# A decoder block on eight cores: the state-space loop reordered, modulation chunks moved into attention

### Which function is being tuned?

```python
def s5_mixer(u, ...):                      # state space, 64 groups of 16 channels, 64 complex states
    abar = exp(a * dt)                     # written with mag, cos, sin
    bu = einsum('bsgc,gpc->bsgp', uf, bb)
    st = associative_scan(combine, (abar, bu), axis=1)
    y = einsum('bsgp,gcp->bsgc', st, c) + d_skip * uf
    vg = gelu(y)
    return vg * sigmoid(vg @ w_glu + b_glu)

mod = silu(c) @ w_mod + b_mod              # six rows of 2048: sh1, sc1, gt1, sh2, sc2, gt2
h = rmsnorm(x, g_mix) * (1.0 + sc1) + sh1
u, q, k, v = split(h @ w_in)
y_ssm = s5_mixer(u, ...)
y_att = dilated_attention(q, k, v, positions)   # three dilations, weighted by their lse
y = concatenate([rmsnorm(y_ssm), rmsnorm(y_att)])
x = x + gt1 * (y @ w_out)
h = rmsnorm(x, g_ffn) * (1.0 + sc2) + sh2
x = x + gt2 * ((silu(h @ w_gate) * (h @ w_up)) @ w_down)
return rmsnorm(x, g_final)
```

### What was edited?

Three parts. In stage one the three small state-space tables are loaded right after `c`, and ScalarE computes their exponential after the two sines of the rotary tables. Six chunks move to steps 3 to 23 of attention, and the load of the second half of V's weights, which uses the same buffer, moves from step 8 to step 23. The state-space loop is reordered: `v_in` and the scan of the next round stand ahead of `y_all` of this one, transposes and sines two rounds ahead; `ctab` has three buffers; `uT`, `T01`, `rotc`, `rots` and `mgt` have two; GpSimd issues the reads of `Ush` in place of SyncE; three chunks stay in the loop, two of them in rounds 1 and 4.

```diff
-        MOD_STEP = {s: (s - 35) // 4 for s in range(35, 60, 4)}
+        MOD_STEP = {s: n for n, s in enumerate([*range(3, 24, 4), *range(35, 60, 4)])}
...
             sp.dma_start(out=cs[:], in_=c_l[:, :]).then_inc(h_cs, 16)
+            for dst, src in ((sre, s_re_l), (sim, s_im_l), (sdt, s_dt_l)):
+                sp.dma_start(out=dst, in_=src[:, :]).then_inc(t_in, 16)
             sp.dma_start(out=posi, in_=pos[0:1, :].partition_broadcast(128)).then_inc(a_pos, 16)
...
             sp.dma_start(out=shsc, in_=b_mod[0:1, 0:4096].partition_broadcast(128)).then_inc(h_bias, 16)
-            for dst, src in ((sre, s_re_l), (sim, s_im_l), (sdt, s_dt_l)):
-                sp.dma_start(out=dst, in_=src[:, :]).then_inc(t_in, 16)
...
-                if h == 2 and i == 0:
-                    pool.wait_ge(a_proj, turn_no["v", 0, 15] + 1)
-                    pool.dma_start(out=wv[:], in_=wiv[:, :, 3584:4096]).then_inc(a_wv, 16)
...
+            pool.wait_ge(a_proj, turn_no["v", 0, 15] + 1)
+            mod_load(pool, 0)
             for s in range(64):
...
                 if s == 33:
                     pool.wait_ge(a_proj, turn_no["v", 1, 15] + 1)
-                    mod_load(pool, 0)
-                if s in MOD_STEP:
+                    mod_load(pool, 6)
+                if s == 23:
+                    pool.wait_ge(g_mm, 6)
+                    pool.dma_start(out=wv[:], in_=wiv[:, :, 3584:4096]).then_inc(a_wv, 16)
+                elif s in MOD_STEP:
                     mod_load(pool, MOD_STEP[s] + 1)
...
-            act.wait_ge(t_in, 48)
-            act.activation(out=sdt, in_=sdt, func=AF.Exp).then_inc(t_act, 1)
             act.wait_ge(a_ang, 1)
             act.activation(out=sinT[:], in_=sinT[:], func=AF.Sin).then_inc(a_sin, 1)
             act.wait_ge(a_ang, 2)
             act.activation(out=cosT[:], in_=cosT[:], func=AF.Sin).then_inc(a_sin, 1)
+            act.wait_ge(t_in, 48)
+            act.activation(out=sdt, in_=sdt, func=AF.Exp).then_inc(t_act, 1)
...
+        MOD_ROUND = {1: 14, 4: 15}
...
             for ct in range(8):
+                if ct < 6:
+                    u_write(ct + 2)
                 if ct < 7:
-                    u_read(ct + 1)
-                if ct < 6:
-                    tab_in(ct + 2)
+                    t_in(ct + 1)
+                if ct < 5:
+                    tab_in(ct + 3)
+                if ct in MOD_ROUND:
+                    mod_store(sp, MOD_ROUND[ct])
                 sp.wait_ge(m_gelu, ct + 1)
...
-                if ct < 7:
-                    t_in(ct + 1)
-                mod_store(sp, 8 + ct)
-                if ct < 6:
-                    mod_bias(sp, 10 + ct)
-                if ct < 6:
-                    u_write(ct + 2)
...
             for ct in range(8):
                 if ct < 6:
-                    u_proj(ct + 2, range(2))
-                mod(ct + 1)
-                y_all(ct)
-                if ct < 7:
-                    g_turn(ct + 1)
-                    lags(ct + 1)
-                if ct < 6:
-                    u_proj(ct + 2, range(2, 4))
+                    u_proj(ct + 2, range(1))
+                if ct == 6:
+                    lags(7)
                 if ct < 7:
                     v_in(ct + 1)
+                if ct < 6:
+                    u_proj(ct + 2, range(1, 4))
+                    lags(ct + 1)
+                    if ct in MOD_ROUND:
+                        mod(MOD_ROUND[ct], ct + 2)
+                    g_turn(ct + 2)
+                y_all(ct)
```

More of the change, by code:

```diff
@@ L978, in build @@
             Bst = sb("Bst", [128, 64, 16], BF16, ph)
-            ctab = [sb("ctab%d" % i, [128, 8, 528], BF16, ph) for i in range(2)]
-            uT = sb("uT", [128, S], BF16, ph)
+            ctab = [sb("ctab%d" % i, [128, 8, 528], BF16, ph) for i in range(3)]
             Ush = [sb("Ush%d" % i, [128, 8, 2, 128], BF16, ph) for i in range(2)]
@@ L983, in build @@
             Kb = sb("Kb", [16, 8, 256], BF16, ph)
-            T01 = sb("T01", [128, 8, 256], BF16, ph)
-            rotc = sb("rotc", [128, 512], F32, ph)
-            rots = sb("rots", [128, 512], F32, ph)
+            T01 = [sb("T01_%d" % i, [128, 8, 256], BF16, ph) for i in range(2)]
+            rotc, rots = ([sb("%s%d" % (n, i), [128, 512], F32, ph) for i in range(2)] for n in ("rotc", "rots"))
+            mgt1 = sb("mgt1", [128, 512], F32, ph)
+            uT1 = sb("uT1", [128, S], BF16, ph)
             vgsh = sb("vgsh", [128, 8, 128], BF16, ph)
@@ L991, in build @@
         ytab, ytmp = spare[:, 0:512], spare[:, 512:1024]
-        mgt = spare[:, 1024:1536]
+        mgt = [spare[:, 1024:1536], mgt1[:]]
+        uT = [wkqs[:, 0:2048], uT1[:]]
         Xst = [spare[:, 1536 + 256 * i:1792 + 256 * i].bitcast(BF16).rearrange("p (g n) -> p g n", n=64) for i in range(2)]
@@ L996, in build @@
         vgd = nc.dram_tensor("vgd", [8, 8, 16, 8, 128], BF16).ap()
-        m_in, m_bst, m_uw, m_ur, m_tp, m_vw, m_vr, s_wgl = (sem(n) for n in ("m_in", "m_bst", "m_uw", "m_ur", "m_tp", "m_vw", "m_vr", "s_wgl"))
-        m_ld = [sem("m_ld%d" % i) for i in range(2)]
+        m_in, m_bst, m_vw, m_vr, s_wgl = (sem(n) for n in ("m_in", "m_bst", "m_vw", "m_vr", "s_wgl"))
+        m_ld, M_LD0 = [*t_sl, t_in], [256, 256, 48]
+        m_uw, m_ur, m_tp = ([sem("%s%d" % (n, i)) for i in range(2)] for n in ("m_uw", "m_ur", "m_tp"))
         m_wu, M_WU0 = a_wkq[1:3], 80
-        (m_pool, m_dt, m_setup, m_mag, m_tab, m_rot, m_mgt, m_proj, m_uT, m_tr, m_trc, m_K, m_V, m_vfree, m_X, m_y, m_gelu) = (sem("m_" + n) for n in (
-            "pool", "dt", "setup", "mag", "tab", "rot", "mgt", "proj", "uT", "tr", "trc", "K", "V", "vfree", "X", "y", "gelu"))
+        (m_pool, m_setup, m_mag, m_tab, m_rot, m_mgt, m_proj, m_uT, m_tr, m_trc, m_K, m_V, m_vfree, m_X, m_y, m_gelu) = (sem("m_" + n) for n in (
+            "pool", "setup", "mag", "tab", "rot", "mgt", "proj", "uT", "tr", "trc", "K", "V", "vfree", "X", "y", "gelu"))
         hview = hT[:].rearrange("p a b -> p (a b)")
@@ L1018, in tab_in, with t_in @@
             def tab_in(ct):
[L1019 to L1023, removed]
+                if ct >= 3:
+                    sp.wait_ge(m_y, ct - 2)
+                sp.dma_start(out=ctab[ct % 3][:].rearrange("p g x -> p (g x)"), in_=cgd[ct]).then_inc(m_ld[ct % 3], 16)
             def u_write(ct):
                 sp.wait_ge(m_uT, 8 * ct + 8)
-                sp.dma_start(out=ud[ct], in_=uT[:].rearrange("p (s x) -> p s x", s=8)).then_inc(m_uw, 16)
-            def u_read(ct):
-                sp.wait_ge(m_uw, 16 * (ct + 1))
+                sp.dma_start(out=ud[ct], in_=uT[ct % 2].rearrange("p (s x) -> p s x", s=8)).then_inc(m_uw[ct % 2], 16)
+            def t_in(ct):
+                sp.wait_ge(m_trc, 6 * ct + 6)
+                sp.wait_ge(m_K, 4 * ct + 4)
                 if ct >= 2:
@@ L1033, in u_read @@
                 for s in range(8):
-                    sp.dma_start(out=Ush[ct % 2][16 * s:16 * s + 16, :, :, :].rearrange("c g h m -> c g (h m)"),
-                                 in_=ud[ct].rearrange("(g c) s x -> s c g x", c=16)[s]).then_inc(m_ur, 16)
-            def t_in(ct):
-                sp.wait_ge(m_trc, 6 * ct + 6)
-                sp.wait_ge(m_K, 4 * ct + 4)
[L1041 to L1044, removed]
+                    sp.dma_start(out=T01[ct % 2][16 * s:16 * s + 16, :, 16 * s:256], in_=Kb[:, :, 0:256 - 16 * s]).then_inc(m_tp[ct % 2], 16)
+            for ct in range(3):
+                tab_in(ct)
+            sp.wait_ge(m_pool, 3)
             u_write(0)
-            u_read(0)
-            sp.wait_ge(m_pool, 2)
             t_in(0)
             u_write(1)
-            mod_store(sp, 7)
-            mod_bias(sp, 9)
+            mod_store(sp, 13)
+            mod_bias(sp, 15)
             for ct in range(8):
+                if ct < 6:
+                    u_write(ct + 2)
                 if ct < 7:
-                    u_read(ct + 1)
-                if ct < 6:
-                    tab_in(ct + 2)
+                    t_in(ct + 1)
[3 more added lines that the diff above has]
+                    mod_store(sp, MOD_ROUND[ct])
                 sp.wait_ge(m_gelu, ct + 1)
@@ L1081, in m_gps, with u_read, next_load @@
             pool.iota(iotaN[:], pattern=[[1, 128]], base=0, channel_multiplier=0, allow_small_or_imprecise_dtypes=True).then_inc(m_pool, 1)
-            pool.memset(T01[:], 0.0).then_inc(m_pool, 1)
-            pool.memset(mgt, 0.0).then_inc(m_pool, 1)
+            for t in T01:
+                pool.memset(t[:], 0.0).then_inc(m_pool, 1)
+            for t in mgt:
+                pool.memset(t, 0.0).then_inc(m_pool, 1)
+            def u_read(ct):
+                pool.wait_ge(m_uw[ct % 2], 16 * (ct // 2 + 1))
+                if ct >= 2:
+                    pool.wait_ge(m_y, ct - 1)
+                for s in range(8):
+                    pool.dma_start(out=Ush[ct % 2][16 * s:16 * s + 16, :, :, :].rearrange("c g h m -> c g (h m)"),
```

(125 more changed lines are left out.)

### What does the profiler show before the change?

The page is one execution under the profiler, slowest core; times in us unless marked ns, Lnnn a source line. Parts: engine busy times, 40 slices in busy tenths (PEclk is TensorE's granted clock), DMA queues, the critical chain, the costliest instruction groups (busy, mean ns, idle before and its releaser), DMA issues.

```text
span 2231.2 us, 28992 instructions; the slowest of 8 cores (2210.6 to 2231.2 us)
## 1 busy us (share of the span) xinstructions
PE 1823.3 (82%) x10320; PEld 869.0 (39%) x10320; DVE 844.1 (38%) x1544; ACT 597.3 (27%) x997; POOL 318.2 (14%) x330
## 2 busy tenths in 40 slices
PE   2414887989699677775478879999999999999997
PEld 0102444554355333332234434444444444444443
DVE  5636747887584323434236620000011000021034
ACT  0105635662256423333143320000000000010013
POOL 1000032321133200000043320000000000100100
PEclk8656998999899888887689989999999999999999
DMA  9976366342597787899977379555555555644546
GB/s 195 171 101 196 114 88 86 60 61 80 91 144 105 93 142 139 159 166 173 187 168 164 95 119 120 78 77 78 78 78 77 78 79 104 117 110 72 88 69 151
DMA packets 275310, 253.79 MB, mean 114 GB/s; under 512 B 78016, under 2 KB 252608, under 8 KB 267488
## 3 DMA queue, kind: packets, MB, share of 16 engines
q0 software_dynamic: 209184, 150.22, 48.8%
q1 hardware_dynamic: 65984, 101.72, 16.1%
HBM read 358.09 MB, written 33.91 MB: 176 GB/s over the span
## 4 chain that ended last, share of the span: by engine, by line
PE 61%; DMA 12%; DVE 9%; issue 6%; ACT 5%; SPq 3%; another core or an unknown queue 2%; POOL 2%; DVEq 0%; POOLq 0%; ACTq 0%
PE ps L1801 27%; PE ps L1805 14%; PE ps L839 5%; DMA wbig<-w_mod 4%; PE ps L1625 3%; PE ps L174 3%; PE ps L829 2%; DMA modd<-mrow 2%; DMA yT<-xb 2%; SPq L1044 2%; DMA ud<-uT 1%; PE ps L1276 1%; DVE yT L693 1%; DMA cgd<-yT 1%
## 5 line engine op out<-in xcount | busy, mean ns | idle before, releaser
L1801 PE MATMUL ps<-yT,hT 128*128 128x512 bf16 x2816 | 610.4, 380 | 1.7 <-ACTq L141 1.7
L1801 PEld LDWEIGHTS ps<-yT,hT 128*128 128x128 bf16 x2816 | 276.0, 98 | 335.8 <-issue 5.3
L1740 DVE TENSOR_TENSOR actT<-ps,sg 128x512 bf16<-128x512 f32 x88 | 60.9, 692 | 554.2 <-PE ps L1801 554.2
L1805 PE MATMUL ps<-yT,actT 128*128 128x512 bf16 x992 | 217.0, 379 | 0.0
L1719 ACT ACTIVATE sg<-ps 128x512 f32<-128x512 f32 x88 | 52.5, 597 | 547.7 <-PE ps L1801 547.7
L839 PE MATMUL ps<-hT,wkqs 128*128 128x512 bf16 x768 | 176.0, 383 | 2.3 <-DVE mrow L182 1.9
L1805 PEld LDWEIGHTS ps<-yT,actT 128*128 128x128 bf16 x992 | 97.1, 98 | 117.0
L174 PE MATMUL ps<-wbig,csb 128*1 128x512 bf16 x256 | 75.4, 461 | 72.9 <-DMA wbig<-w_mod 55.9
L1276 PE MATMUL ps<-hT,wkqs 128*128 128x512 bf16 x512 | 125.9, 410 | 1.4 <-ACTq L141 1.4
L829 PE MATMUL ps<-wbig,hT 128*128 128x512 bf16 x512 | 119.1, 393 | 1.9 <-ACT V L486 1.9
L913 PE MATMUL ps<-hT 128*128 128x512 bf16 x128 | 45.5, 533 | 80.3 <-DMA hT<-w_mod 80.3
(11 more groups left out here) (289 smaller groups left out, 2340.8 us busy)
## 6 DMA issues: line engine op xcount, KB each, us to landing
wbig<-w_mod POOLq DMA_DIRECT2D x16, 2048.0 KB, 20.8
hT<-w_gate POOLq DMA_DIRECT2D x22, 1024.0 KB, 10.4
hT<-w_up POOLq DMA_DIRECT2D x22, 1024.0 KB, 14.5
hT<-w_mod POOLq DMA_DIRECT2D x8, 2048.0 KB, 31.3
yT<-w_down POOLq DMA_DIRECT2D x31, 512.0 KB, 7.7
wkqs<-w_in POOLq DMA_DIRECT2D x24, 512.0 KB, 9.5
cgd<-yT SPq DMA_DIRECT2D x64, 132.0 KB, 2.0
ctab<-cgd SPq DMA_DIRECT2D x8, 1056.0 KB, 8.5
```

Of the source, the lines that this page charges most:

```text
L1740: dve.tensor_tensor(out=actT[:, f, hc * 512:(hc + 1) * 512], in0=ps[4 + n % 4], in1=sg[n % 2][:], op=ALU.mult).then_inc(f_act, 1)
L1801: mm = pe.matmul(ps[bank], lhsT=wt[:, kt, f2 * 128:(f2 + 1) * 128], rhs=h2T[:, kt, tsl], start=(kt == 0), stop=(kt == KT - 1))
L1805: return pe.matmul(ps[tt], lhsT=actT[:, 4 * fb + fi, tt * 128:(tt + 1) * 128], rhs=wdslot(11 * dc + fb)[:, fi, :], start=(fb == 0 and fi = ...
```

### How long did it take before?

| what | value |
|---|---|
| median of 3 runs | 2224.65 us |
| profiled execution, its own time and span | 2232.78 us, 2231.2 us |
| TensorE busy | 1823.3 us (82%) |
| VectorE, ScalarE, GpSimd busy | 844.1, 597.3, 318.2 us |
| chunk matmuls (L174), 16 chunks | x256, 75.4 us busy, mean 461 ns |
| chunk loads `wbig<-w_mod` | x16, 2048 KB each, 20.8 us to landing |
| window 950 to 1000 us (loop) | TensorE 39.15 us, VectorE 17.16 us, DMA share 0.91 |
| window 120 to 200 us (stage one) | TensorE 9.49 us, DMA share 0.75 |

### What was predicted before the run?

In the state-space loop TensorE was said to do most of the work but wait often. 2224.65 - 85 (loop) - 16 (stage one) + 42 (attention) = 2166, stated as 2155 us for tighter packing; range 2115 to 2195.

### Faster or slower?

The kernel now needs 0.88% less time.

The kernel became 0.9% faster, a little over a quarter of the 70 us that were forecast: fast executions stand to those of the kernel before as 0.9912, 95% interval [0.9888, 0.9936], so about 2205 us against 2224.87 us (0.9912 x 2224.87), 19.6 us less. The median over all four executions, 2268.93 us, is higher only because two of them were disturbed (a die at a lower clock); the ratio leaves those out. The profiled execution took 2206.46 us, its slowest core 2204.8 us against 2231.2 us before.

What follows compares the result with a forecast made beforehand.

Steps and rivals of the forecast that it cites:

- Loop round: State-space loop: a round falls from 33.2 us to 25 us, saving 6 x 8 = 48 us as waits shrink.
- The removed chunk matmuls: State-space loop: six chunks leave at 4.7 us of TensorE time each, so 28 us of matmuls go.
- Ahead of the first round: Before the loop's first round, where a chunk's load held the chain for 24.53 us: 25 us saved.
- Loop's tail: End of the state-space loop, where T01's shifted copy held the chain for 16.72 us: 12 us saved.
- Stage one: ScalarE's 51.97 us wait for small tables: VectorE's chain moves up about 25 us, of which 16 us counted as saved.
- Attention's first half: Six chunks moved here cost 7 us each, 42 us, through added matmuls, load waits and delayed table stores.
- the loop might pack tighter: State-space loop: allowance by which the summed 2166 us was stated as 2155 us.
- The rival that was written down: Chunk waits cost 120 us in attention, GpSimd gathers hold loop gain to 80 us: 2249 us; slower had chance 0.04.
- The rival's main cost: Attention: in-order waits for chunk loads and stores cost 20 us each, 120 us; slower had chance 0.04.

### Why was the prediction wrong?

**The main cause of what was measured.** The kernel took 0.9912 of the time before, where 0.97 was forecast. Six modulation chunks left the state-space loop, and the reordering of the loop gave back almost half of what that saved. With the chunks moved alone, in the old order, the loop (first projection to gate) took 267.3 us against 325.0 us, and the kernel stood at 0.9777 of the time before; with the reorder it took 293.5 us. The new order puts the next round's state input (`v_in`) one projection tile behind the round's output (`y_all`), while u goes to DRAM and back through eight small copies that are only issued around the end of `y_all`. TensorE waited 41.1 us for these copies in six rounds; in the kernel before it waited for them once, for 10.0 us. With `v_in` put behind all four tiles and the scan behind VectorE's other work, everything else as changed, the waits fell to 1.8 us, the loop to 241.6 us and the ratio to 0.9631. The tail of the loop, 73.6 us there, did not gain, and it holds 13.5 of the 26.2 us that the reorder gave back; its cause is open (below).

**Loop round, forecast 25 us, measured 31.2 us: the step that failed.** A round had taken 33.2 us; six rounds were to save 48 us and saved about 12 (6 x 2.0). The forecast said that scan and transposes run a round ahead and so the waits of TensorE shrink. But running ahead took the distance from the path of u through DRAM, and a new wait of 6.9 us a round stood there; it was put at nothing, although the trace of the kernel before showed u's store and gather as a serial path (store 4.5 us, gathers 3.5 us to landing, eight issues between them). With the chunks gone and the old order kept a round took 28.2 us, with `v_in` late 22.9 us. Two other terms of the loop were nearer. The removed chunk matmuls were forecast at 6 x 4.7 = 28 us; TensorE's busy time for chunks in the loop fell from 45.14 us (144 matmuls) to 10.84 us (48). Ahead of the first round 25 us were forecast; about 20 us is what is left of the 32.5 us up to the last projection when the rounds' 12 us are taken off, an estimate.

**The wait also cost clock.** Removing 6.9 us of wait shortened the round by 8.3 us. The granted clock over five rounds rose from 0.85 to 0.97, as a mean of stretches at its two levels of 1.2 and 2.4 GHz, and the 32 matmuls behind the wait went from 1.93 to 1.04 us, which is 0.9 of the 1.4 us beyond the wait; the other 0.5 us isn't assigned. Before these matmuls TensorE had sat idle for 5.0 to 8.2 us. The Trainium skill's page "TensorE: Matmul & The Clock Gate" (section "HAM oscillation — how this bites in real kernels") describes a loop that waits for a DMA in every tile and restarts at the low clock each time. This trace agrees: a `v_in` matmul took 314 ns in the median behind the wait and 219 ns without it.

**Loop's tail, forecast -12 us, measured +1.0 us.** Failed. The chunks' departure alone gave these 12 us (72.5 to 60.0 us), and the new order took them back (73.5 us). By TensorE's waits, the wait for the shifted copies of the lag table T01 was 8.3 us in the kernel before and 22.0 us after, where the forecast had it shrink, and the gate's wait for `vgd` grew from 18.5 to 29.2 us. Holding back an early load of w_out took 10 us from the first wait and gave 14 us to the second. Which step of the new order lengthened them is not shown.

**Stage one, forecast -16 us, measured -8.2 us.** Right mechanism: ScalarE's wait of 51.97 us for the small tables is gone, and this part of the change alone was worth 0.5%. What was mis-sized is how far the chain moves up: 25 us forecast, 10 us measured. The sines ended at 56.2 against 66.5 us, because the positions, now behind the three tables in the queue, landed at 24.3 us, while VectorE before read them at 8.08 us. The transfer of x took 36.13 us in place of 40.03 us.

**Attention's first half, forecast +42 us, measured +12.6 us.** This cost was oversized by 29 us, and that hid part of the loop's miss. The chunk loads do set the pace of this stretch (20.3 to 22.0 us each, one close after the other from 298 to 400 us), as forecast. But TensorE waited for them only 11.5 us, in five waits, and the old first half had gaps: a table store held the chain for 18.85 us, and the 89.97 busy microseconds in a hundred, from which the cost was forecast, belong to the stretch from 400 us on. From 300 to 400 us TensorE had been busy for 78.41 us, and it rose to 89.78 us. With the chunks moved and nothing else, the stretch grew by 8.3 us (203.8 to 212.1 us). That the chunks' work went into these gaps is argued from the windows.

**The sum.** Forecast -85 - 16 + 42 = -59 us, told as -70 because the loop might pack tighter, for which no row was given; measured, by the medians of the cores, -31.5 for the loop with its tail, -8.2, +12.6, and -4.5 for what no term spoke of, -31.6 in all. The two errors, 53.5 us too much gain in the loop and 29.4 us too much cost in attention, stand against each other, and without the second the miss would have been larger. The rival that was written down had gathers issued by GpSimd hold the loop's gain down. The gathers did, but the loop gained 31.5 us and not the 80 us of that rival, and the wait went away with GpSimd still as the issuer once `v_in` stood later, so their place in the order was enough to explain it; the issuer was not changed by itself. The rival's main cost, 20 us a chunk in attention, did not come.

### What carries over to other kernels?

When a step is pulled a round ahead, write down for every input of it, DRAM bounces too, how much work lies between the producer's last instruction and the new place; if that is less than store, issue and landing together (17 us in one such round here), expect the step to wait. Another buffer moved only a third of such a wait (41.1 to 27.5 us), a later place in the order nearly all of it (to 1.8 us). And when a change has two parts, one that takes work out and one that reorders, time them apart: the small sum here hid a gain of 2.2% and a loss of 26 us in the loop.

### What did the runs show that was not expected?

Gathers issued by GpSimd landed after a median of 5.7 us (32 copies of 64 KB from 860 to 990 us), those of the kernel before, issued by SyncE, after 3.5 us although the DMA share was higher then (0.84 against 0.64 from 840 to 1000 us). The issuer was not changed alone, so this isn't shown to be its doing.

Three table loads of 32 KB put ahead of the positions' load of 1024 KB lengthened its time to landing from 6.3 to 21.4 us, beside the first weight loads. With stage one's part of the change alone it was 20.0 to 21.6 us on the eight cores, against 6.2 to 7.6 us before, so this does come from the order of these loads.
